# GpSimd's substitution steps: the semaphore wait carried by the instruction itself

## What was changed

The waits of the step's two instructions, and that of the copy behind the last step, are attached to the instruction that needs them. The semaphore, the value waited for, the order of instructions and all arithmetic stay.

```diff
                 for i in range(15, 0, -1):
                     yield T * n + SOLVE + (16 - i)
-                    own.wait(pool)
                     own.up(pool.tensor_tensor(out=tw[:, 0:i, i:16], in0=x[:, 0:i, i:i + 1].to_broadcast([32, i, 16 - i]),
-                                              in1=u[:, i:i + 1, i:16].to_broadcast([32, i, 16 - i]), op=ALU.mult))
-                    own.wait(pool)
+                                              in1=u[:, i:i + 1, i:16].to_broadcast([32, i, 16 - i]),
+                                              op=ALU.mult)._wait_ge(own_pool, own.n))
                     own.up(pool.tensor_tensor(out=u[:, 0:i, i:16], in0=u[:, 0:i, i:16], in1=tw[:, 0:i, i:16],
-                                              op=ALU.subtract))
+                                              op=ALU.subtract)._wait_ge(own_pool, own.n))
                 yield T * n + BACK
-                own.wait(pool)
-                pool.tensor_copy(out=UVb[n % 2][:, :, 1, :], in_=u.rearrange("p a b -> p b a")).then_inc(uvb_ok, 1)
+                pool.tensor_copy(out=UVb[n % 2][:, :, 1, :], in_=u.rearrange("p a b -> p b a"))._wait_ge(own_pool, own.n).then_inc(uvb_ok, 1)
```

## The program it belongs to

```python
A = jnp.where(strict, jnp.einsum('bhnid,bhnjd->bhnij', k_beta, k) * decay, 0.0)
sol = lax.linalg.triangular_solve(eye + A, rhs, left_side=True, lower=True, unit_diagonal=True)
u, w = sol[..., :DV], sol[..., DV:]
...
def step(S, inp):
    qd, w_c, u_c, a_c, ks, gl = inp
    v_new = u_c - jnp.einsum('bhck,bhkv->bhcv', w_c, S)
    o = jnp.einsum('bhck,bhkv->bhcv', qd, S) + jnp.einsum('bhij,bhjv->bhiv', a_c, v_new)
    S = S * jnp.exp(gl)[..., None, None] + jnp.einsum('bhck,bhcv->bhkv', ks, v_new)
    return S, o
...
mix = jnp.concatenate([o, y_c], axis=-1)
return x + mix @ w_out          # then the final rmsnorm
```

## Baseline

| what | value |
|---|---|
| median of 3 runs | 1062.88 us (1060.65 to 1063.72) |
| the profiled execution, slowest core | span 1061.2 us (cores 1048.4 to 1061.2) |
| TensorE busy | 949.4 us, 89% |
| GpSimd busy | 586.7 us, 55%, x1434 |
| ScalarE, VectorE busy | 591.8 us, 562.8 us |
| chain that ended last | PE 63%, DVE 9%, issue 8%, DMA 8%, ACT 5%, POOL 4% |
| 200 to 700 us: TensorE, GpSimd busy | 464.73 us, 371.00 us of 500 |

### Profiler output for the unedited kernel

How to read it: one execution, slowest core, us unless ns; L and a number is a source line. 1 busy time by engine, 2 the same in 40 slices (tenths; PEclk the granted TensorE clock), 3 DMA queues, 4 the chain that set the end, 5 groups by cost and what they waited for, 6 DMA issues and landing times.

```text
span 1061.2 us, 22767 instructions; the slowest of 8 cores (1048.4 to 1061.2 us)
## 1 busy us (share of the span) xinstructions
PE 949.4 (89%) x5445; PEld 618.6 (58%) x5445; DVE 562.8 (53%) x1414; ACT 591.8 (56%) x1128; POOL 586.7 (55%) x1434
## 2 busy tenths in 40 slices
PE   1268799999999999999999899999999999999997
PEld 0244577677677677767777677776544444444443
DVE  2444456566556556556556556665544544434343
ACT  4555476776776776776776776775542222222221
POOL 1204777677786687787787677775355454320000
PEclk9999799999999999999999999999999999999999
DMA  8702222232232222222232222231257553004442
GB/s 204 194 28 43 50 51 47 44 55 50 44 57 37 54 46 48 54 50 45 53 56 45 47 51 43 53 55 19 40 124 113 72 75 56 1 1 159 159 159 100
DMA packets 86494, 71.22 MB, mean 67 GB/s; under 512 B 39232, under 2 KB 72800, under 8 KB 86368
## 3 DMA queue, kind: packets, MB, share of 16 engines
q1 hardware_dynamic: 65808, 48.75, 17.5%
q0 software_dynamic: 20560, 21.01, 14.2%
HBM read 71.80 MB, written 18.94 MB: 86 GB/s over the span
## 4 chain that ended last, share of the span: by engine, by line
PE 63%; DVE 9%; issue 8%; DMA 8%; ACT 5%; POOL 4%; SPq 2%; DVEq 0%; ACTq 0%; POOLq 0%
PE p_pb L759 20%; PE p_pb L777 10%; PE p_pb L605 9%; PE p_pb L671 8%; PE p_pb L618 5%; PE p_pb L631 3%; DMA s_Grow<-scr_g 3%; DVE s_td L1084 3%; DVE s_Xf L1040 2%; DMA s_Xb<-scr_x 2%; DMA scr_x<-s_Xf 2%; POOL s_UVb L500 2%; SPq L371 1%; PE p_pb L643 1%; POOL s_tw L497 1%
## 5 line engine op out<-in xcount | busy, mean ns | idle before, releaser
L759 PE MATMUL p_pb<-s_hT,s_wbuf 128*128 128x512 bf16 x1024 | 229.5, 380 | 0.0
L605 PE MATMUL p_pb<-s_hT,s_wbuf 128*128 128x512 bf16 x768 | 225.1, 390 | 0.6 <-DVE s_AQ L1063 0.6
L497 POOL TENSOR_TENSOR s_tw<-s_Xb,s_UVb 32x15 f32<-32x15 f32 (+7 forms) x480 | 144.0, 300 | 86.2 <-DMA s_Xb<-scr_x 33.1
L500 POOL TENSOR_TENSOR s_UVb<-s_UVb,s_tw 32x15 f32<-32x15 f32 (+7 forms) x480 | 151.6, 316 | 70.0 <-POOL s_tw L497 1.9
L759 PEld LDWEIGHTS p_pb<-s_hT,s_wbuf 128*128 128x128 bf16 x1024 | 96.9, 98 | 111.5 <-issue 0.8
L547 POOL TENSOR_TENSOR s_acc<-s_Bsb,s_acc 128x512 f32<-128x512 f32 x32 | 40.5, 1266 | 109.6 <-DVE s_xp L1164 109.6
L605 PEld LDWEIGHTS p_pb<-s_hT,s_wbuf 128*128 128x128 bf16 x768 | 62.8, 99 | 47.8 <-issue 9.1
L1096 DVE TENSOR_TENSOR s_UV<-s_UVc,s_diagm 128x512 fp32r<-128x512 f32 x64 | 43.3, 717 | 53.7 <-DMA s_UVc<-scr_uv 53.3
L631 PE MATMUL p_pb<-s_hT,s_wbuf 128*128 128x512 bf16 x256 | 70.4, 384 | 0.0
L1111 DVE TENSOR_TENSOR s_W<-s_W,p_pb 128x512 fp32r<-128x512 f32 x64 | 44.0, 688 | 47.9 <-PE p_pb L671 47.3
L1148 DVE TENSOR_TENSOR s_xp<-p_pb,s_Csb 128x512 f32<-128x512 f32 x32 | 22.1, 692 | 85.0 <-PE p_pb L759 82.4
(11 more groups left out here) (161 smaller groups left out, 2263.9 us busy)
## 6 DMA issues: line engine op xcount, KB each, us to landing
s_wbuf<-wsg POOLq DMA_DIRECT2D x64, 256.0 KB, 5.6
s_xt<-x SPq DMA_DIRECT2D x16, 512.0 KB, 10.6
s_Grow<-scr_g SPq DMA_DIRECT2D x32, 256.0 KB, 3.9
scr_x<-s_Xf SPq DMA_DIRECT2D x32, 256.0 KB, 2.4
s_xr<-x SPq DMA_DIRECT2D x16, 512.0 KB, 4.2
y<-s_yt SPq DMA_DIRECT2D x16, 512.0 KB, 2.9
s_wo<-wout POOLq DMA_DIRECT2D x4, 1024.0 KB, 14.5
scr_uv<-s_UVb SPq DMA_DIRECT2D x32, 64.0 KB, 1.7
```

The lines of the kernel that those rows point to most:

```text
L497: own.up(pool.tensor_tensor(out=tw[:, 0:i, i:16], in0=x[:, 0:i, i:i + 1].to_broadcast([32, i, 16 - i]), in1=u[:, i:i + 1, i:16].to_broadca ...
L500: own.up(pool.tensor_tensor(out=u[:, 0:i, i:16], in0=u[:, 0:i, i:16], in1=tw[:, 0:i, i:16], op=ALU.subtract))
L605: i = pe.matmul(bank(key)[:, :], lhsT=w[:, c, col[s]:col[s] + 128], rhs=hT[:, c, blk(tb)], start=(c == 0), stop=(c == 7))
L759: i = pe.matmul(bank(key)[:, :], lhsT=wbuf[g % 2][:, ch, col:col + 128], rhs=hT[:, ch, blk(tb)], start=(ch == 0), stop=(ch == 7))
```

## Measured

The edit hardly moved the run time (+0.39%).

The change makes the kernel slower: 1065.80 us median against 1061.14 us for the kernel before in the same comparison (12 runs each), a ratio of 1.0039 with a 95% interval of 1.0023 to 1.0054. The prediction was 1060.0 us in a range of 1055.0 to 1063.5 us.

What follows compares the result with a forecast made beforehand. The prediction took TensorE to bound the kernel; half of its 5.2 us wait for the cleared state and a little for the first units gave about 3 us off 1062.88, so 1060.0 us, range 1055.0 to 1063.5 us.

Steps and rivals of the forecast that it cites:

- The saving between GpSimd's instructions: Before GpSimd's 480 subtractions and 480 multiplications: a third to a half of the idle time goes, 1.5 us per unit.
- TensorE's wait on GpSimd between 200 and 700 us: TensorE waits 5.2 us in 6 waits for the state that GpSimd clears; half of it was counted as saved.
- The way named for it: Inverse ready 1.5 us earlier, so SyncE, which waited 27.7 us for it, fetches some Xb earlier and the clearing comes forward.
- the rest would become GpSimd's waiting for the blocks `Xb`: GpSimd's saved time, near 50 us in all, hardly lies on the path; what remains becomes its wait for Xb.
- "A little" for the first units: A small unquantified gain in the first units, counted with half of the 5.2 us into about 3 us.
- the 3 us forecast: Whole kernel: half of TensorE's 5.2 us wait and a little for the first units, about 3 us off 1062.88.
- The step that failed: TensorE is busy 464.73 of 500 us from 200 to 700 us, so only shortening one of its few waits counts.
- The way named in which it would get slower: Attached waits seen later, inverses 1 or 2 us per unit later, VectorE's spreading delays TensorE: about 1067 us; chance of slower 0.08.

## Review

### Why the prediction was wrong

The main cause: the changed kernel leaves 0.08 us instead of 0.15 us between GpSimd's dependent instructions, and the four instructions per unit with which VectorE computes the decay rows `td`, with both inputs in SBUF, run beside them and lose. Td rose from 374 to 417 ns in the mean. So `W`, the part of the inverse that VectorE computes next and TensorE waits for, came later: TensorE's wait for it went from 6.6 to 11.5 us between 200 and 700 us, and a unit from 19.85 to 20.06 us, 5.7 us over 28 units. With the wait attached only in the eight late steps, beside td, the kernel took 1066.36 us against 1060.98 (ratio 1.0033, interval 1.0008 to 1.0057), and td 423 ns; with it attached only in the seven early steps it took 1059.54 us (0.9975, 0.9955 to 0.9995), and td stayed at 373 ns.

The two engines' rows in one unit, core 1. Before, GpSimd's multiplication and subtraction of one step, and VectorE's four td:

```profile
438.58 0.39 POOL L497 TENSOR_TENSOR s_tw<-s_Xb,s_UVb 32x63 f32<-32x63 f32 x1
439.11 0.46 POOL L500 TENSOR_TENSOR s_UVb<-s_UVb,s_tw 32x63 f32<-32x63 f32 x1
```

```profile
438.46 1.26 DVE L1084 SCALAR_TENSOR_TENSOR s_td<-s_Grow,s_gc,s_mneg 128x128 f32<-128x128 f32 x4
```

After:

```profile
438.16 0.29 POOL L499 TENSOR_TENSOR s_UVb<-s_UVb,s_tw 32x55 f32<-32x55 f32 x1
438.54 0.26 POOL L496 TENSOR_TENSOR s_tw<-s_Xb,s_UVb 32x48 f32<-32x48 f32 x1
438.87 0.28 POOL L499 TENSOR_TENSOR s_UVb<-s_UVb,s_tw 32x48 f32<-32x48 f32 x1
439.23 0.25 POOL L496 TENSOR_TENSOR s_tw<-s_Xb,s_UVb 32x39 f32<-32x39 f32 x1
439.55 0.26 POOL L499 TENSOR_TENSOR s_UVb<-s_UVb,s_tw 32x39 f32<-32x39 f32 x1
```

```profile
438.16 1.47 DVE L1082 SCALAR_TENSOR_TENSOR s_td<-s_Grow,s_gc,s_mneg 128x128 f32<-128x128 f32 x4
```

Before, two instructions of the substitution start beside the four td, and it is these that are drawn out, to 0.39 and 0.46 us. After, five start within the four td, none of them drawn out (0.25 to 0.29 us), and VectorE needs 0.21 us more. The loser changed sides: from the engine with time to spare to the one ahead of TensorE. The same comes out over the units from 200 to 680 us, in the mean of the eight cores: the substitution's instructions that overlap td took together 0.21 us a unit more than the median of their shape before and 0.02 us after, while the four td took 0.18 us more after. With the early steps alone attached the first figure was 0.18 us, with the late ones alone 0.05 us. By what rule the hardware lets the one or the other in at the shorter gap no run shows.

Point by point:

- The saving between GpSimd's instructions, estimated at 50 ns for each and near 50 us in all: right. It was 68 ns before a subtraction and 52 ns before a multiplication, some 57 us.
- TensorE's wait on GpSimd between 200 and 700 us, of which half was expected to go (5.2 us for the cleared state): 2.5 us are left on the same core, but that is luck, as this wait varies between cores: in the mean of the eight it fell from 3.6 to 2.9 us. The way named for it held as far as SyncE: its waiting for the inverse fell from 27.7 to 3.8 us.
- That the rest would become GpSimd's waiting for the blocks `Xb`: only in part. This wait rose from 24.9 to 33.1 us between 200 and 700 us, but 43.6 us of waiting for VectorE arose ahead of `Xoff`, where there had been none on this core.
- "A little" for the first units: too small. From the first step of the first substitution to the first clearing of the state it took 34.6 us instead of 37.2 in the mean of the cores, 2.6 us less: there TensorE waits for ScalarE and ScalarE for GpSimd, and TensorE's wait in the second unit fell from 8.16 to 5.30 us on core 5. The waits before 200 us hadn't been followed back to GpSimd. The two gains together come near the 3 us forecast, by luck: the one was counted too high and the other too low.
- The step that failed is that only a shorter wait of TensorE was counted, with GpSimd acting on the other engines through semaphores alone; that its denser instructions could lengthen VectorE's had no term in the sum. It cost 5.7 us over 28 units, more than both gains. VectorE and GpSimd also meet at SBUF. The trace of the kernel before already had the sign of it in the drawn-out rows (a subtraction with 32x63 takes 0.31 us alone and 0.46 us beside td).
- The way named in which it would get slower (an attached wait is seen later, the inverses come later) didn't happen. VectorE's waiting for the returned inverses fell from 35.2 to 20.7 us (200 to 700 us).

Two controls of the cause: with td moved behind the second update of W, attaching all waits took 1040.50 us and separate waits 1046.91 us, so the change loses nothing there. And with a separate wait put in front of every attached one the idle time was 146 ns again, td 373 ns, and the kernel took 1061.76 us against 1062.55 (ratio 0.9991, 0.9973 to 1.0009).

The Trainium skill, page "SBUF — State Buffer", section "SBUF: two separate sides", says that VectorE and GpSimd share a pair of SBUF ports as an exclusive lock, which an instruction of VectorE with two SBUF inputs needs against a GpSimd instruction that reads SBUF, and that the loser blocks for the whole instruction. With td moved to where GpSimd's long instructions run, the trace agrees with the blocking: of two td that follow each other one took 0.35 us and the next 3.20 us. It goes further, too: the block lasted not for one instruction of GpSimd but over three that followed each other without a gap. The trace also agrees with who is hit: td suffers, while VectorE's instructions of the same size with one input in PSUM stay at 279 to 280 ns (L1040 before, L1038 after, 200 to 700 us).

### What to carry to other kernels

An engine that is off the critical path still acts on the engine that shares SBUF with it: before its instructions are packed more closely, look for rows of the other engine with two SBUF inputs in the same stretch, and for who waits behind them. Where there are such rows, pack only the stretches without them, or move those rows off the path first: here attaching the waits in the early steps alone gave a ratio of 0.9975, in the late ones 1.0033, and moving td turned the same change from a loss of 4.5 us into a gain of some 6 us. A saving at one place can pay early and cost later, so the first and the steady units are best measured apart, and the first ones from the first instruction that was changed, as what lies ahead of it differs between executions (1.4 us here).

### What the runs showed of the hardware that was not expected

- A VectorE instruction can be kept out across several GpSimd instructions: 3.20 us for a td of 0.35 us, until three that followed each other without a gap were through.
- The size of the gap decided here who was drawn out. At 0.15 us between GpSimd's instructions td took 374 ns in the mean and GpSimd's beside it were longer, 0.21 us a unit; at 0.08 us td took 417 ns and GpSimd's beside it nearly kept their time, 0.02 us a unit.
- A wait carried by the instruction saved 68 ns on GpSimd before a dependent subtraction (146 to 78 ns) and 52 ns before a multiplication (111 to 59 ns) against a wait instruction in front of it. With both, nothing is saved (146 ns before a subtraction).
